# The second x set's mean square one GLU chunk later, with the first sigmoids ahead of its root

## The chip, the cores and the metric

The kernel runs on the 8 cores of one Trainium2 chip. Every core runs the same program on its own slice of the tokens and reads all the weights. The time is the device time of the slowest core, in microseconds (us); the cores do not talk to each other. The median of three runs before the change is 338.58 us (338.08 to 339.51).

## The reference, cut to what matters

One decoder layer in float32 for 512 prompt tokens and 8 sample tokens. Only the head of it matters here:

```
xn = rmsnorm(x, norm1_g)                       # x * rsqrt(mean(x*x) + EPS) * g
q, k, v, glu, gates = split(xn @ w_in)
u = glu_a * sigmoid(glu_b)                     # GLU
c = causal_dwconv(u_ext, conv_w, conv_b)       # 31 taps
attention (3 head groups), conv branch, gated merge, w_o, residual
h + square(relu(rmsnorm(h) @ w_ff1)) @ w_ff2
```

## The kernel before, in words

Each core owns 64 prompt tokens and one sample token. It holds x in two sets of 258 columns (`xn`, index 0 and 1; features lie on the partitions in 8 tiles). Set 0 holds the convolution's window and is read by the GLU chunks; set 1 holds the lines of keys and the core's own tokens and is read by the q, most k/v and the gate chunks.

The weights come in 75 chunks of 1 MB, in the order of the table `ORDER`: five GLU chunks (0 to 4), then q chunks (Q) and the last three GLU chunks in turn, the first k/v chunk (KV 0) as chunk 13, and later gates, convolution output, attention output, w_o and the MLP. Chunk c lies in one of five raw buffers (a sixth comes into use later); its load on SyncE's (SP's) queue waits until the chunk that last held the buffer is done. Chunks after Q and GLU are split: ScalarE (ACT) writes the rounded part (`w_high`, line 738), VectorE (DVE) the remainder (`w_low`, line 946), and TensorE (PE) multiplies high by high, low by high and high by low (lines 530, 531, 535). Of x the same split is made once for each set: `x_high` on ACT (line 779), `x_low` on DVE (line 950).

Each engine works through its own program in order. ACT and DVE run over the chunks with `jobs(e)`, then `later(e)`; both begin `jobs(e)` with a wait until PE has finished chunk e. PE has short jobs that stand between the two halves of a chunk (the table `AMID`) or behind it (`BEHIND`).

The RMSNorm of a set goes over three engines. ACT squares the 8 tiles (line 753). DVE sums them in two halves into `sq` (line 958). PE multiplies by a matrix of 1/D (line 602, the short job `x_mean`), so that every partition gets the mean. ACT takes the root as Ln and Exp (lines 742 and 744, `x_inverse_root`), for which the table set LN_EXP must be loaded. DVE scales xn (line 965, `x_scale`). GLU chunk 0 reads x without the root and is scaled behind it (lines 982, 983). The sigmoid of the gate half (line 774) needs the table set SIGMOID (line 926); DVE multiplies (line 971, `glu_gate`) into `u`. The sigmoid of chunk n waits for the product of chunk n-2.

PE accumulates in four banks in turn. The first half of GLU chunk 3 takes the bank that the first sigmoid of chunk 1 must have read (semaphore `sig_done`), its second half the bank that the product u of chunk 1 has read. From chunk 4 on DVE also does the convolution: for each of 8 tiles two products with the taps (line 1156) and a sum (line 1159).

Of the kernel before, what the change touches and what calls it, by code (L numbers as in the profile page):

```python
# [69 lines left out]
LN_EXP, SIGMOID = "natural_log_exp_and_others", "sigmoid_and_others"  # L70
CHUNK = 2048
HALF = 512
GLU, Q, KV, CONV, GATE, ATTN, MERGE, FF1, FF2 = "glu", "q", "kv", "conv_out", "gate", "attn_out", "w_o", "ff1", "ff2"
# [16 lines left out]
AT = {chunk: c for c, chunk in enumerate(ORDER)}  # L90
# [17 lines left out]
AMID = {c: [] for c in range(CHUNKS)}  # L108
BEHIND = {c: [] for c in range(CHUNKS)}
AMID[AT[GLU, 0, 0]] += [("x_mean", 0)]  # L110
AMID[AT[GLU, 2, 0]] += [("x_mean", 1)]
CACHE_T_AT = [KV_AT[_j] for _j in range(7, 11)]
for _p in range(PAIRS):
    BEHIND[CACHE_T_AT[_p]] += [("cache_t", _p)]
# [75 lines left out]
def build_step(nc, weights, xt, x_own, consts, norm1_gain, params, q_gain, cache_k, cache_v, state, y, k_out, v_out, u_out,  # L190
               k_copy, v_copy, state_copy):
    ctx = ExitStack()
    with ctx:
        def sem(name):
            return ctx.enter_context(nc.semaphore(name))
# [125 lines left out]
        def acc(*key):  # L321
            return ps[:, ACC[key] % ACC_BANKS, :]

        def aux(job):
            return ps[:, AUX_BANK + AUX[job] % 2, :]

        def by_tile(buffer):

            return buffer[:, :].rearrange("p (k t c) -> p k t c", k=KT, t=2)
# [35 lines left out]
        x_high_done, x_low_done = sem("x_high_done"), sem("x_low_done")  # L365
# [58 lines left out]
        def wait_aux(engine, job):  # L424
            engine.wait_ge(aux_full[AUX[job] % 2], AUX[job] // 2 + 1)
# [56 lines left out]
        def _(pe):  # L482
            def open_acc(*key):

                if ACC[key] >= ACC_BANKS:
                    pe.wait_ge(*acc_read(*ACC_ORDER[ACC[key] - ACC_BANKS]))
# [33 lines left out]
            def kv_chunk(c, j):  # L520

                x_set = int(j % G > 0)
                s = SPLIT_INDEX[c]
                w_high, w_low = by_tile(high[s % HIGH]), by_tile(low[s % LOW])
                pe.wait_ge(high_done, s + 1)
                for tile in range(2):
                    out = acc(KV, j, tile)[:, 0:XC]
                    open_acc(KV, j, tile)
                    for k in range(KT):
                        pe.matmul(out, w_high[:, k, tile, :], x_high[:, x_set, k, :], start=k == 0, stop=False)  # L530
                        pe.matmul(out, w_high[:, k, tile, :], x_low[:, x_set, k, :], start=False, stop=False)  # L531
                    if tile == 0:
                        pe.wait_ge(low_done, s + 1)
                    for k in range(KT):
                        mm = pe.matmul(out, w_low[:, k, tile, :], x_high[:, x_set, k, :], start=False, stop=k == KT - 1)  # L535
                    if tile == 0:
                        amid(c)
                mm.then_inc(chunk_done, 1)
# [143 lines left out]
            def amid(e):  # L682
                for job in AMID[e]:
                    short(job)
# [35 lines left out]
        def _(act):  # L720
# [19 lines left out]
            def inverse_root(dst, src, scale, ln, exp, n):  # L740

                act.activation(dst, src, ACT.Ln, scale=scale, bias=eps[0:dst.shape[0], :]).then_inc(ln, 1)  # L742
                act.wait_ge(ln, n)
                act.activation(dst, dst, ACT.Exp, scale=-0.5).then_inc(exp, 1)
# [10 lines left out]
            def x_inverse_root(i):  # L755
                wait_aux(act, ("x_mean", i))
                inverse_root(rstd[:, i, :], aux(("x_mean", i))[:, 0:XC], 1.0, x_ln, x_rstd, i + 1)
# [4 lines left out]
            def jobs(e):  # L762
# [11 lines left out]
                    act.activation(glu_sig[:, n % 2, :], b, ACT.Sigmoid).then_inc(sig_done, 1)  # L774
                if e in (2, 3):

                    i = 3 - e
                    act.wait_ge(x_norm, (i + 1) * KT)
                    act.activation(x_high[:, i, :, :], xn[:, i, :, :], ACT.Copy).then_inc(x_high_done, 1)
                if kind == Q and half == 1:  # L780
# [72 lines left out]
            def later(e):  # L853

                if e == CONV_SUM_AT[-1] + 1:

                    act.wait_ge(conv_sum, KT)
                    load_cache(cache_k)
                if e == 2:
                    act.dma_start(gain_q[:, :], q_gain).then_inc(gain_in, 16)  # L860
                    act.dma_start(mask, consts[:, 3 * P:]).then_inc(mask_in, 16)
                if e == Q_NORM_AT:

                    act.wait_ge(q_sum, G)
                    norms = stat[0:ROWS, Q_STAT:Q_STAT + G * HEADS]
                    inverse_root(norms, norms, 1.0 / E, q_ln, q_rstd, 1)
                if e == S_PV_AT + 1:
                    act.wait_ge(attn_done, 2 * PAIRS + 2)
                    act.activation(attn_high[:, :, :], attn[:, :, :], ACT.Copy).then_inc(attn_high_done, 1)
                if e == S_PROBS_AT - 1:  # L870
                    job = ("s_probs", 0)
                    wait_aux(act, job)
                    act.activation(s_prob_t[:, 0:2, :], aux(job)[:, 0:2 * HEADS], ACT.Copy).then_inc(s_probs_t, 1)
                    act.activation(s_prob_t[0:S_ROWS[2], 2, :], aux(job)[0:S_ROWS[2], 2 * HEADS:3 * HEADS], ACT.Copy).then_inc(s_probs_t, 1)
                if e == GATE_AT:
                    act.preload_act_table_set(SIGMOID)
                    act.wait_ge(gate_in, 2)
                    act.activation(gate_0[:, :, :], gate_0[:, :, :], ACT.Sigmoid).then_inc(gate_done, 1)
                if e == CONV_ACT_AT:
                    act.wait_ge(c_gain, 2)  # L880
                    act.activation(c_act[:, :, :], c_tiles, ACT.Sigmoid).then_inc(c_sig, 1)
                if e == CONV_ACT_AT + 1:
                    act.wait_ge(c_act_done, 1)
                    act.activation(c_high[:, :, :], c_act[:, :, :], ACT.Copy).then_inc(c_high_done, 1)
                if e == AT[CONV, 0, 0]:
                    act.preload_act_table_set(LN_EXP)
                if e == H_T_AT[0] - 1:
                    h_part(0)
                if ORDER[e][0] == KV:
                    j = ORDER[e][1]  # L890
                    p, g = j // G, j % G
                    wait_aux(act, ("k_mean", j))
                    if j >= 2:
                        act.wait_ge(k_done, j - 1)
                    inverse_root(rstd[:, j % 2, :], aux(("k_mean", j))[:, 0:XC], 1.0, k_ln, k_rstd, j + 1)
                    wait_aux(act, ("v_t", j))
                    if p >= 2:
                        wait_aux(act, ("pv", p - 2))
                    act.activation(v_tok[:, p % 2, g, :, :], aux(("v_t", j))[:, 0:2 * P], ACT.Copy).then_inc(v_tok_done, 1)
                if e in SCORES_AT:  # L900

                    p = SCORES_AT.index(e)
                    act.wait_ge(score_read, p + 1)
                    act.activation(score[:, :], score[:, :], ACT.Exp, scale=-1.0, bias=one(P_MIN + p),
                                   accum_out=one(P_SUM + p)).then_inc(exp_done, 1)
                if e == CONV_MEAN_AT:
                    act.wait_ge(c_centred, 1)
                    act.activation(c_sq[:, :], c_all[:, :], ACT.Square).then_inc(c_sq_done, 1)
                if e == S_SCORES_AT:
                    act.wait_ge(s_min, 1)  # L910
                    act.activation(s_prob[:, :], aux(("s_scores", 0))[0:HEADS, 0:S_ALL + G], ACT.Exp, scale=-1.0,
                                   bias=one(S_MIN, HEADS), accum_out=one(S_SUM, HEADS)).then_inc(s_exp, 1)
                for i in range(2):
                    if e == FF0 - 1 + i:
                        act.wait_ge(h_done, i + 1)
                        if i:
                            act.wait_ge(h_sq_done, i)
                        act.activation(h_sq[:, :], h[:, i * HALF:(i + 1) * HALF], ACT.Square,
                                       accum_out=one(H_SQ + i, ROWS)).then_inc(h_sq_done, 1)
# [2 lines left out]
            act.wait_ge(eps_done, 1)  # L922
            x_inverse_root(0)
            x_squares(1)
            x_inverse_root(1)
            act.preload_act_table_set(SIGMOID)
            for e in range(CHUNKS):
                jobs(e)
# [9 lines left out]
        def _(dve):  # L938
# [34 lines left out]
            def jobs(e):  # L973
# [14 lines left out]
                        glu_gate(n, a)  # L988
                if e == 0:
                    x_squares_sum(1)  # L990
                if e == 1:
                    x_scale(1)
                if e in (2, 3):
                    i = 3 - e
                    dve.wait_ge(x_high_done, e - 1)
                    left_over(x_low[:, i, :, :], xn[:, i, :, :], x_high[:, i, :, :], x_low_done)
                if e == AT[GLU, KT - 1, 0] + 1:

# [381 lines left out]
```

## Time and profile before

| | us |
|---|---|
| median of three runs | 338.58 (338.08 to 339.51) |
| the profiled execution's own time | 341.51 |
| span of its slowest core, core 5 | 339.7 |
| spans of the eight cores | 336.9, 337.3, 339.2, 339.3, 336.6, 339.7, 339.2, 334.9 |
| PE busy on core 5 | 313.7 (92%) |
| DVE busy | 240.8 (71%) |
| ACT busy | 190.2 (56%) |
| GpSimd (POOL) busy | 20.1 (6%) |
| moved by DMA | 92.65 MB, mean 273 GB/s |

The span runs from the first to the last instruction of a core; the profiled time adds what lies around it. Busy shares are means over stages with different limits, so each stage is to be read by itself. The mean granted TensorE clock was 0.980 of full speed on core 5, 0.984 on core 3 and 0.989 or 0.990 on the others.

### The profile page before, as it was taken

The page shows a single profiled execution, that of the slowest core. Times are in us where ns is not written, and L with a number is a line of the kernel's source. Part 1 is how long each engine was busy: PE and PEld are TensorE (multiplying, and loading weights), DVE is VectorE, ACT ScalarE, POOL GpSimd, SP SyncE. Part 2 cuts the span into 40 slices and gives each one's busy share as a digit, 9 for nine tenths or more (in the row PEclk, how much of TensorE's full clock was granted, in tenths as well). Part 3 has the DMA queues.
Part 4 walks back from the last instruction along what each step waited for, and adds up shares of the span by engine and source line. Part 5 has one row for each costly group of instructions (what it writes and reads, how often), then busy time and mean ns, then how long its engine had stood idle before and what let it go on. Part 6 is the DMA issues. An engine that isn't in the chain of part 4 may idle for free.

```text
span 339.7 us, 4636 instructions; the slowest of 8 cores (334.9 to 339.7 us)
## 1 busy us (share of the span) xinstructions
PE 313.7 (92%) x1787; PEld 228.9 (67%) x1787; DVE 240.8 (71%) x229; ACT 190.2 (56%) x231; POOL 20.1 (6%) x32
## 2 busy tenths in 40 slices
PE   0897999999699999999999999997899999998986
PEld 0797857767478999999987675543456655654543
DVE  1564799996995456364466569976797987777775
ACT  3224410346255456456467597555599976777751
POOL 2000030033002002002202000000000000000000
PEclk9997999999979999999999999999699999999999
DMA  5999998999999999652999999999999999999951
GB/s 120 312 312 332 331 326 283 294 277 283 270 269 289 244 252 264 180 159 84 231 269 247 228 260 276 292 314 342 334 326 341 341 300 352 334 327 342 335 208 31
DMA packets 16479, 92.65 MB, mean 273 GB/s; under 512 B 2278, under 2 KB 4647, under 8 KB 6474
## 3 DMA queue, kind: packets, MB, share of 16 engines
q1 hardware_dynamic: 14844, 89.47, 86.9%
q10 hardware_dynamic: 1102, 1.76, 2.4%
q0 software_dynamic: 512, 1.13, 1.1%
q8 instruction: 14, 0.23, 0.3%
q14 instruction: 7, 0.06, 0.1%
HBM read 91.22 MB, written 8.06 MB: 292 GB/s over the span
## 4 chain that ended last, share of the span: by engine, by line
PE 42%; DMA 25%; DVE 15%; issue 7%; ACT 7%; SPq 3%; DVEq 0%; ACTq 0%
DMA w_raw<-weights 13%; DMA w_raw_x_low<-weights 8%; PE ps L535 6%; PE ps L530 6%; PE ps L531 6%; PE ps L583 5%; DVE w_low L946 5%; DVE prod L1156 5%; PE ps L578 5%; PE ps L579 5%; DMA xn<-xt 4%; ACT w_high L738 2%; PE ps L617 2%; PE ps L697 2%; DVE c_all L1159 1%
## 5 line engine op out<-in xcount | busy, mean ns | idle before, releaser
L946 DVE TENSOR_TENSOR w_low<-w_raw,w_high 128x2048 fp32r<-128x2048 f32 x54 | 123.4, 2290 | 17.1 <-ACT w_high L738 9.5
L738 ACT ACTIVATE w_high<-w_raw 128x2048 fp32r<-128x2048 f32 x54 | 103.1, 1912 | 23.3 <-DMA w_raw<-weights 20.4
L530 PE MATMUL ps<-x_high,w_high 128*128 128x258 f32 x192 | 49.7, 296 | 0.0
L531 PE MATMUL ps<-x_low,w_high 128*128 128x258 f32 x192 | 47.3, 283 | 0.0
L530 PEld LDWEIGHTS ps<-x_high,w_high 128*128 128x128 f32 x192 | 36.4, 189 | 0.8 <-issue 0.6
L531 PEld LDWEIGHTS ps<-x_low,w_high 128*128 128x128 f32 x192 | 36.4, 189 | 0.6 <-issue 0.5
L515 PEld LDWEIGHTS ps<-xn,w_raw 128*128 128x128 f32 x224 | 32.5, 197 | 2.4 <-issue 1.6
L515 PE MATMUL ps<-xn,w_raw 128*128 128x158 f32 x224 | 33.5, 309 | 0.1
L742 ACT ACTIVATE rstd<-ps,stat 128x258 f32<-128x258 f32 x14 | 6.7, 479 | 42.5 <-PE ps L617 35.4
L578 PE MATMUL ps<-w_high,h_high 128*65 128x512 f32 x64 | 26.4, 413 | 3.1 <-DVE h_low L950 3.1
L535 PE MATMUL ps<-x_high,w_low 128*128 128x258 f32 x192 | 27.1, 284 | 0.3 <-DVE w_low L946 0.3
L579 PE MATMUL ps<-w_high,h_low 128*65 128x512 f32 x64 | 26.1, 408 | 0.0
L578 PE MATMUL ps<-w_high,hid_high 128*65 128x512 f32 x64 | 25.2, 394 | 0.0
L579 PE MATMUL ps<-w_high,hid_low 128*65 128x512 f32 x64 | 25.1, 392 | 0.0
L535 PEld LDWEIGHTS ps<-x_high,w_low 128*128 128x128 f32 x192 | 24.8, 189 | 0.5 <-DVE w_low L946 0.5
L554 PE MATMUL ps<-w_raw,xn 128*65 128x512 f32 x48 | 21.6, 592 | 0.0
L946 DVE TENSOR_TENSOR w_low<-w_raw_x_low,w_high 128x2048 fp32r<-128x2048 f32 x8 | 18.3, 2283 | 2.7 <-ACT w_high L738 2.5
L583 PE MATMUL ps<-w_low,h_high 128*65 128x512 f32 x64 | 18.3, 409 | 1.1 <-DVE w_low L946 1.1
L1156 DVE TENSOR_TENSOR prod<-u,par 128x1024 f32<-128x1024 f32 (+1 forms) x16 | 19.0, 1226 | 0.1
L738 ACT ACTIVATE w_high<-w_raw_x_low 128x2048 fp32r<-128x2048 f32 x8 | 15.4, 1920 | 6.0 <-DMA w_raw_x_low<-weights 6.0
L583 PE MATMUL ps<-w_low,hid_high 128*65 128x512 f32 x64 | 17.5, 396 | 1.1 <-DVE w_low L946 1.1
L1159 DVE TENSOR_REDUCE c_all<-prod 128x64 f32<-128x1984 f32 x8 | 17.8, 2220 | 0.3
(171 smaller groups left out, 431.6 us busy)
## 6 DMA issues: line engine op xcount, KB each, us to landing
w_raw<-weights SPq DMA_DIRECT2D x67, 1024.0 KB, 12.9
w_raw_x_low<-weights SPq DMA_DIRECT2D x8, 1024.0 KB, 13.6
xn<-xt SPq DMA_DIRECT2D x4, 516.0 KB, 10.4
k_copy<-cache_k SPq DMA_DIRECT2D x8, 256.0 KB, 10.3
v_copy<-cache_v SPq DMA_DIRECT2D x8, 256.0 KB, 13.4
k_copy<-cache_k SPq DMA_DIRECT2D x4, 255.5 KB, 9.8
v_copy<-cache_v SPq DMA_DIRECT2D x4, 255.5 KB, 12.6
w_raw<-weights SPq DMA_DIRECT2D x2, 256.0 KB, 8.5
```

Source lines behind the costliest of these rows:

```text
L515: mm = pe.matmul(acc(GLU, n, tile)[:, 0:GLU_N], w[:, k, tile, :], x, start=k == 0, stop=k == KT - 1)
L530: pe.matmul(out, w_high[:, k, tile, :], x_high[:, x_set, k, :], start=k == 0, stop=False)
L531: pe.matmul(out, w_high[:, k, tile, :], x_low[:, x_set, k, :], start=False, stop=False)
L535: mm = pe.matmul(out, w_low[:, k, tile, :], x_high[:, x_set, k, :], start=False, stop=k == KT - 1)
L554: mm = pe.matmul(out, xn[:, 1, k0 + k, OWN_AT:OWN_AT + ROWS], w[:, k, :], start=half == 0 and k == 0, stop=half == 1 and k == 3)
L578: pe.matmul(out, rows_high[:, k0 + k, :], w_high[:, k, :], start=first and k == 0, stop=False)
L579: pe.matmul(out, rows_low[:, k0 + k, :], w_high[:, k, :], start=False, stop=False)
L583: mm = pe.matmul(out, rows_high[:, k0 + k, :], w_low[:, k, :], start=False, stop=last and k == 3)
L738: act.activation(high[s % HIGH][:, :], raw[b][:, :], ACT.Copy).then_inc(high_done, 1)
L946: dve.tensor_tensor(low[s % LOW][:, :], raw[RAW_BUFFER[c][0]][:, :], high[s % HIGH][:, :].bitcast(F32), ALU.subtract).then_inc(low_done, 1)
L1156: dve.tensor_tensor(prod[:, :, t0:t0 + taps], windows(u[:, t, u0:u0 + OWN], taps), by_tap, ALU.mult).then_inc(prod_done, 1)
L1159: dve.tensor_reduce(c_tiles[:, t, 0:OWN], prod[:, :, :], AX.X, ALU.add).then_inc(conv_sum, 1)
```

## The change

The mean of set 1 (`x_mean`, 1) moves from the middle of GLU chunk 2 to the middle of GLU chunk 3. ACT no longer takes its root ahead of the loop: it loads SIGMOID right behind the squares and does the sigmoids of chunks 0, 1 and 2 first. The root stands in `later(2)`, between a load of LN_EXP and one of SIGMOID. DVE scales set 1 at chunk 2 in place of 1. The two splits of x change places: set 0 at chunk 2, set 1 at chunk 3. The k/v chunks wait for both low parts of x.

```
-AMID[AT[GLU, 2, 0]] += [("x_mean", 1)]
+AMID[AT[GLU, 3, 0]] += [("x_mean", 1)]
@@ kv_chunk (PE)
+                pe.wait_ge(x_low_done, 2)
                 pe.wait_ge(high_done, s + 1)
@@ jobs (ACT)
                 if e in (2, 3):
-                    i = 3 - e
+                    i = e - 2
                     act.wait_ge(x_norm, (i + 1) * KT)
                     act.activation(x_high[:, i, :, :], xn[:, i, :, :], ACT.Copy).then_inc(x_high_done, 1)
@@ later (ACT)
                 if e == 2:
+                    act.preload_act_table_set(LN_EXP)
+                    x_inverse_root(1)
+                    act.preload_act_table_set(SIGMOID)
                     act.dma_start(gain_q[:, :], q_gain).then_inc(gain_in, 16)
@@ ahead of ACT's loop
             x_squares(1)
-            x_inverse_root(1)
             act.preload_act_table_set(SIGMOID)
@@ jobs (DVE)
-                if e == 1:
+                if e == 2:
                     x_scale(1)
                 if e in (2, 3):
-                    i = 3 - e
-                    dve.wait_ge(x_high_done, e - 1)
+                    i = e - 2
+                    dve.wait_ge(x_high_done, i + 1)
                     left_over(x_low[:, i, :, :], xn[:, i, :, :], x_high[:, i, :, :], x_low_done)
```

In three places the order of the instructions shows it. The lines of the changed kernel stand 1 to 5 higher than those of the kernel before. First ACT, from the squares of set 1 to the split of x, before:

```order
L753 ACTIVATE x_sq<-xn 128x258 x8
L742 ACTIVATE rstd<-ps,stat 128x258
L744 ACTIVATE rstd<-rstd 128x258
L926 ACT_TABLE_LOAD
L774 ACTIVATE glu_sig<-glu_sig 128x158
L774 ACTIVATE glu_sig<-ps 128x158 x2
L779 ACTIVATE x_high<-xn 128x2064
L860 DMA gain_q<-q_gain 65x192
L861 DMA cst<-consts 128x768
L774 ACTIVATE glu_sig<-ps 128x158
L779 ACTIVATE x_high<-xn 128x2064
```

and now:

```order
L754 ACTIVATE x_sq<-xn 128x258 x8
L930 ACT_TABLE_LOAD
L775 ACTIVATE glu_sig<-glu_sig 128x158
L775 ACTIVATE glu_sig<-ps 128x158 x2
L780 ACTIVATE x_high<-xn 128x2064
L862 ACT_TABLE_LOAD
L743 ACTIVATE rstd<-ps,stat 128x258
L745 ACTIVATE rstd<-rstd 128x258
L864 ACT_TABLE_LOAD
L865 DMA gain_q<-q_gain 65x192
L866 DMA cst<-consts 128x768
L775 ACTIVATE glu_sig<-ps 128x158
```

The root (Ln, Exp) has moved behind three sigmoids and one of the two x_high copies, which is now set 0's, and stands between two more table loads. Next DVE, from the first product u to the first product of the convolution (`prod`), before:

```order
L971 TENSOR_TENSOR u<-u,glu_sig 128x158
L971 TENSOR_TENSOR u<-ps,glu_sig 128x158
L965 SCALAR_TENSOR_TENSOR xn<-xn,gain_61,rstd 128x258 x8
L971 TENSOR_TENSOR u<-ps,glu_sig 128x158
L950 TENSOR_TENSOR x_low<-xn,x_high 128x2064
L971 TENSOR_TENSOR u<-ps,glu_sig 128x158
L950 TENSOR_TENSOR x_low<-xn,x_high 128x2064
L971 TENSOR_TENSOR u<-ps,glu_sig 128x158
L1156 TENSOR_TENSOR prod<-u,par 128x64x16
```

and now:

```order
L975 TENSOR_TENSOR u<-u,glu_sig 128x158
L975 TENSOR_TENSOR u<-ps,glu_sig 128x158 x2
L969 SCALAR_TENSOR_TENSOR xn<-xn,gain_61,rstd 128x258 x8
L954 TENSOR_TENSOR x_low<-xn,x_high 128x2064
L975 TENSOR_TENSOR u<-ps,glu_sig 128x158
L954 TENSOR_TENSOR x_low<-xn,x_high 128x2064
L975 TENSOR_TENSOR u<-ps,glu_sig 128x158
L1160 TENSOR_TENSOR prod<-u,par 128x64x16
```

The product of chunk 2 now stands ahead of the scaling, and the first x_low behind the scaling is set 0's, whose x_high was copied long before. Last PE in chunks 2 and 3, as the difference (`w_raw_51` holds chunk 2, `w_raw_52` chunk 3; each half of a chunk is 8 matmuls):

```order
-L515 MATMUL ps<-xn,w_raw_51 128x158 x8
-L602 MATMUL ps<-sq,cst 128x258 x2
-L515 MATMUL ps<-xn,w_raw_51 128x158 x8
-L515 MATMUL ps<-xn,w_raw_52 128x158 x16
+L515 MATMUL ps<-xn,w_raw_51 128x158 x16
+L515 MATMUL ps<-xn,w_raw_52 128x158 x8
+L603 MATMUL ps<-sq,cst 128x258 x2
+L515 MATMUL ps<-xn,w_raw_52 128x158 x8
```

The two matmuls of the mean have moved back by one chunk, or 16 matmuls.

## Rows read from the trace of the kernel before

**Rows 1.** The chain of waits, core 5: start us, us, piece.
```profile
10.13 14.74 DMA xn<-xt
...
26.27 1.91 DVE sq L958
28.23 0.72 PE ps L602 x2
...
29.91 1.28 ACT L926
...
71.36 2.21 DVE w_low L946
73.62 1.23 PE ps L535 x8
...
204.60 14.89 DMA w_raw<-weights
```

**Rows 2.** Windows of core 5: stretch, its us, each engine's busy us, clock, DMA.
```profile
28.20:42.30 14.10, 14.07 (x85) 13.32 (x86) 8.87 (x15) 7.25 (x10) 0.00 (x0) 0.88 1.01 333
42.30:73.60 31.30, 31.04 (x150) 20.08 (x148) 30.96 (x27) 8.08 (x10) 2.87 (x2) 1.00 0.96 297
94.20:192.00 97.80, 97.53 (x730) 87.95 (x731) 55.99 (x71) 55.42 (x89) 9.02 (x18) 0.98 0.85 224
204.60:239.00 34.40, 30.41 (x134) 16.36 (x132) 27.21 (x24) 22.15 (x16) 0.56 (x1) 0.98 0.99 308
```

**Rows 3.** Timeline of ACT, core 5: start us, us, instruction [idle before <-releaser].
```profile
28.96 0.48 ACT L742 ACTIVATE rstd<-ps,stat 128x258 f32<-128x258 f32 x1 [2.73 <-PE ps L602]
29.48 0.42 ACT L744 ACTIVATE rstd<-rstd 128x258 f32<-128x258 f32 x1
...
31.21 0.34 ACT L774 ACTIVATE glu_sig<-glu_sig 128x158 f32<-128x158 f32 x1
...
35.45 1.93 ACT L779 ACTIVATE x_high<-xn 128x2064 fp32r<-128x2064 f32 x1 [2.65 <-DVE xn L965]
```

**Rows 4.** Timeline of DVE, core 5.
```profile
31.68 0.32 DVE L971 TENSOR_TENSOR u<-u,glu_sig 128x158 f32<-128x158 f32 x1 [3.50 <-ACT glu_sig L774]
...
32.15 3.26 DVE L965 SCALAR_TENSOR_TENSOR xn<-xn,gain,rstd 128x258 f32<-128x258 f32 x8
35.33 0.32 DVE L971 TENSOR_TENSOR u<-ps,glu_sig 128x158 f32<-128x158 f32 x1
37.40 2.31 DVE L950 TENSOR_TENSOR x_low<-xn,x_high 128x2064 fp32r<-128x2064 f32 x1 [1.76 <-ACT x_high L779]
39.63 0.32 DVE L971 TENSOR_TENSOR u<-ps,glu_sig 128x158 f32<-128x158 f32 x1
...
42.31 1.22 DVE L1156 TENSOR_TENSOR prod<-u,par 128x1024 f32<-128x1024 f32 x1
```

**Rows 5.** Timeline of PE on core 3, whose phase is core 5's.
```profile
25.86 0.60 PE L602 MATMUL ps<-sq,cst 128*128 128x258 f32 x2
...
31.84 8.84 PE L515 MATMUL ps<-xn,w_raw 128*128 128x158 f32 x64 [0.79 <-ACT glu_sig L774]
...
70.19 0.69 PE L530 MATMUL ps<-x_high,w_high 128*128 128x258 f32 x1
...
73.58 1.23 PE L535 MATMUL ps<-x_high,w_low 128*128 128x258 f32 x8 [0.91 <-DVE w_low L946]
```

**Rows 6.** The load of chunk 3 on core 5: its issue, and us from issue to landing.
```profile
L441 SPq DMA_DIRECT2D w_raw<-weights x1: 448/448/448, 10.8 to 10.8; - x1
...
DMA to landing us min/median/max: 17.3/17.3/17.3
```

**Rows 7.** Timeline of PE, core 5: two waits.
```profile
28.23 0.70 PE L602 MATMUL ps<-sq,cst 128*128 128x258 f32 x2 [1.92 <-DVE sq L958]
...
94.25 1.15 PE L617 MATMUL ps<-sq,cst 128*128 128x258 f32 x2 [3.60 <-DVE s_q L1015]
```

**Rows 8.** Timeline of PE, core 6: the first of these waits.
```profile
28.27 0.70 PE L602 MATMUL ps<-sq,cst 128*128 128x258 f32 x2 [2.62 <-DVE sq L958]
```

**Rows 9.** Window of core 6, in the columns of rows 2.
```profile
28.20:42.30 14.10, 13.23 (x86) 11.82 (x87) 8.84 (x16) 7.23 (x10) 0.00 (x0) 1.00 1.00 330
```

More of the change, by code:

```diff
@@ L110 @@
 AMID[AT[GLU, 0, 0]] += [("x_mean", 0)]
-AMID[AT[GLU, 2, 0]] += [("x_mean", 1)]
+AMID[AT[GLU, 3, 0]] += [("x_mean", 1)]
 CACHE_T_AT = [KV_AT[_j] for _j in range(7, 11)]
@@ L524, in kv_chunk @@
                 w_high, w_low = by_tile(high[s % HIGH]), by_tile(low[s % LOW])
+                pe.wait_ge(x_low_done, 2)
                 pe.wait_ge(high_done, s + 1)
@@ L775, in jobs @@
                 if e in (2, 3):
-                    i = 3 - e
+                    i = e - 2
                     act.wait_ge(x_norm, (i + 1) * KT)
@@ L859, in later @@
                 if e == 2:
+                    act.preload_act_table_set(LN_EXP)
+                    x_inverse_root(1)
+                    act.preload_act_table_set(SIGMOID)
                     act.dma_start(gain_q[:, :], q_gain).then_inc(gain_in, 16)
@@ L924, in _ @@
             x_squares(1)
-            x_inverse_root(1)
             act.preload_act_table_set(SIGMOID)
@@ L990, in jobs @@
                     x_squares_sum(1)
-                if e == 1:
+                if e == 2:
                     x_scale(1)
                 if e in (2, 3):
-                    i = 3 - e
-                    dve.wait_ge(x_high_done, e - 1)
+                    i = e - 2
+                    dve.wait_ge(x_high_done, i + 1)
                     left_over(x_low[:, i, :, :], xn[:, i, :, :], x_high[:, i, :, :], x_low_done)
```

## Prediction

> **What bounds the kernel now.** I read the chain of waits first, since it names the engine that sets the end in each stretch. On core 5 it starts with the transfer of x set 1, which lands at 24.87 us, goes through the squares, DVE's sum, PE's mean, the root and the load of the SIGMOID table, and then stays on DVE up to the first `w_low`, at whose end PE starts KV 0's first low matmul at 73.62 us [rows 1]. Behind that it runs on PE, and from 204.60 us on it is mostly transfers of weights that were issued when a `w_low` freed a buffer [rows 1].
>
> The windows say the same. From 42.3 to 73.6 us DVE is busy 30.96 of 31.30 us: whatever makes the first convolution product start earlier moves the whole stretch. PE is as busy there on core 5 (31.04 us), so I looked for PE's waits on another core of the same phase [rows 2]: on core 3 PE has worked its way to KV 0 at 70.19 us and waits 0.91 us for `w_low` [rows 5]. So DVE is the bound of that stretch, and PE has 0.91 us to spare. From 94.2 to 192 us PE is busy 97.53 of 97.80 us and the DMA share is 0.85: what PE gets earlier it keeps. From 204.6 us on the DMA share is 0.99 [rows 2]; the loads are gated by buffers, so an earlier start of the stage is an earlier start of its transfers.
>
> The last view is the timeline of ACT and DVE between 28 and 43 us. There DVE stands still for 3.50 us (root and table load) and for 1.76 us (it has just scaled set 1 and waits until ACT has copied the same set to x_high) [rows 4]. Both waits are touched by the change.
>
> **The change part by part**, on core 5's clock.
>
> *When the root is ready.* The squares end where DVE's second sum begins, at 26.27; the sum ends at 28.18 [rows 1]. Now the load of SIGMOID comes right behind the squares: 26.27 + 1.28 = 27.55. In the rows the first u product starts 31.68 - 31.21 = 0.47 us behind the first sigmoid [rows 3, 4], which gives 28.0; DVE is free at 28.2, so the products of chunks 0 and 1 run from 28.2 to 28.7 (they are 0.24 apart: two of them from 31.68 to 32.15). The sigmoid of chunk 2 waits for the first product and for chunk 2. PE ends the first half of chunk 2 at 25.86 [rows 5]. A chunk takes 8.84 / 2 = 4.4 us there, a half 2.2, so with nothing between the halves chunk 2 is done at 28.1. The sigmoid stands at 28.5 to 28.8, the copy of x_high set 0 (1.93 us [rows 3]) ends at 30.7, and the load of LN_EXP at 32.0.
>
> *Is the mean there by then?* PE goes into chunk 3 at 28.15: its weights land at 10.8 + 17.3 = 28.1 [rows 6], and the sigmoid of chunk 1 is read at about the same time. First half to 30.35. The mean's two matmuls cost 0.60 + 0.72 [rows 1, 5], so it is ready at 31.7, 0.3 us ahead of the table. So ACT's table sets the root: Ln starts at 32.0, and Exp ends 29.48 + 0.42 - 28.96 = 0.94 us later [rows 3]. DVE scales set 1 at 33.0 in place of 32.15: **0.85 us later**. DVE stands idle from 29.2 on, longer than before, with nothing else in its order that it could do.
>
> *What DVE then saves.* From the start of the scaling to the first convolution product it took 42.31 - 32.15 = 10.16 us [rows 4]. Now: scaling 35.33 - 32.15 = 3.18, x_low set 0 without a wait 39.63 - 37.40 = 2.23 (its x_high has been there since 30.7), one u product 0.23 (39.63 to the next x_low), x_low set 1 2.23, another product 0.23. That is 8.10 us. x_high set 1 starts as the scaling ends, at 36.2, and is done at 38.2, before DVE asks for it at 38.65. So the wait of 1.76 us is covered by the other set's x_low, and a product is out of the way: **2.06 us less**.
>
> *The sum*: +0.85 - 2.06 = **-1.2 us** at the first convolution product (41.1 in place of 42.31), and, as DVE never waits up to 73.6 us, at KV 0's first low matmul (72.4).
>
> *Table loads.* Two more at 1.28 us. The one of LN_EXP is in the sum. The second, of SIGMOID, ends at 34.2, where ACT has only the small sigmoid of chunk 3 to do before 36.2; it is covered by DVE's scaling, with 1.7 us to spare and 0.4 more behind the copy. In the trace the load at 29.91 ends at 31.19 and the sigmoid starts at 31.21, so a load costs its 1.28 and no more [rows 1, 3].
> The Trainium skill (ScalarE: Activation LUTs, "What ACT_TABLE_LOAD costs") puts every switch of the set at about 2.66 us, 1.28 of load and 1.38 of drain. By that page, as an estimate, the sum would be +0.2. The trace agrees with the 1.28 and shows 0.02 us, not 1.38, up to the next instruction.
>
> *PE.* The wait for DVE's sum (1.92 us on core 5, 2.62 on core 6 [rows 7, 8]) and that for the first sigmoid (0.79 [rows 5]) go. On core 3's clock chunk 4 ended at 31.84 + 8.84 = 40.7; now it ends at 28.15 + 8.84 + 1.3 = 38.3, 2.4 us earlier. Q chunks need scaled set 1, ready at 36.2: no wait. All GLU and Q chunks up to KV 0 keep this lead, but it buys nothing: KV 0's first low matmul waits for `w_low`, so the wait there grows from 0.91 to 0.91 + 2.4 - 1.2 = 2.1 us. The earlier chunks free their buffers earlier, which makes DMA no worse. The added wait for `x_low_done` costs nothing: 40.9 us against 67.8. The two small DMAs behind the root on ACT's queue stood beside the copy of 35.45 [rows 3]; now they go out beside or behind the load that ends at 34.2, so none is later.
>
> So -1.2 us on the span, 339.7 to 338.5; the profiled execution's own time 341.51 becomes 340.3. The median of the runs stood 2.9 us below the profiled time, so the median becomes 338.58 - 1.2 = **337.4 us**. A measurement of this kernel can tell about 0.5% (1.7 us) from no change: the likeliest result is a small gain below that line.
>
> **The rivals.**
>
> *A. PE's longer wait at KV 0 lowers its clock (slower side).* Core 5 waited 1.92 us at 28.23 and then had a mean clock of 0.88 over 14.1 us [rows 2, 7], which is 1.7 us of PE's time at full clock lost. Core 6 waited 2.62 us at the same place and kept 1.00 [rows 8, 9]. So a wait of about two microseconds sometimes costs the clock. At 28 us the loss was hidden by PE's slack. At KV 0 it is not: from there the chain is PE's. On a core that gets it the sum is -1.2 + 1.7 = +0.5, and the slowest core decides: 339.1 us. It decides from a wait somewhere near 2 us. Against: of the two cores read, the one with the longer wait kept the clock. 20%.
>
> *B. The transfers at the end take it back.* The DMA share is 0.99 from 204.6 us and core ends spread from 334.9 to 339.7. If the weights come at the chip's rate and not by buffers, an earlier start is lost: 338.6 us. For it: nothing in the chain but transfers of 14.89 us there [rows 1]. Against: the share is 0.85 up to 192 us, so no backlog is carried in [rows 2]. 17%.
>
> *C. A table load costs more behind a long copy.* In the rows the load stands behind a short Exp; the new one stands behind the 1.93 us copy of x_high. If ACT lost as much again as the load's 1.28 us there, the root and all behind it would be 1.3 us later: 338.7 us, and a gap would stand around the load. Against: nothing of the kind around the load in rows 1 and 3. 4%.
> The Trainium skill's rule named above (ScalarE: Activation LUTs, "What ACT_TABLE_LOAD costs") would give such a gap, of 1.38 us, and an estimate of 338.8 us.
>
> *D. More than the sum.* On cores where PE's lead and earlier loads count as well, up to PE's full 2.4 us: 336.2 us. It would need PE, and not DVE, to bound up to KV 0, against rows 2 and 5; but a change of core phases at the end may do the same. 12%.
>
> Forecast (within 0.7 us of 337.4): 47%.
>
> **How the numbers follow.** Likeliest 337.4. Range 335.9 to 339.6: from D with the spread of the runs (0.5 us down) to A with the same up. Faster by over 0.5% (under 336.9): D and, with the spread of a median, a third of the forecast: 0.28. Slower by over 0.5% (over 340.3): part of A, if several cores lose the clock more than once, or a lasting shift in the tail: 0.08. Within: 0.64.
>
> **What would show it.** In the profile of the changed kernel: sigmoids from 27.6 us; a table load that starts at 30.7 and Ln at 32.0 right behind it, with the mean ready before; scaling at 33.0; x_low twice with only one u product between and no wait; the first convolution product at 41.1; PE's wait for `w_low` at KV 0 of about 2.1 us and the low matmul at 72.4. The prediction is wrong if Ln waits for PE's mean (chunk 3 late), if DVE waits for x_high, if 1.2 us at 72.4 is gone at 94 or 192 us, or if the clock in 72 to 78 us is under 1.00 on the slowest core.

## The result: 0.4% slower

Over twenty runs of each kernel, the changed kernel's median is 340.0 us against 338.56, a ratio of 1.004 with a 95% interval of 1.0027 to 1.0053: +1.4 us (0.9 to 1.8). The forecast was -1.2 us, and the range ended at 339.6. By the bound of 0.5% set in the prediction, this is still "within". Ratios, here and below, leave out executions in which one die or both ran at a lower clock, so that those of e4, e6, e7 and e8 rest on three to five executions of the version each.

The profiled execution of the changed kernel took 338.9 us, the shortest of its twenty, and that of the kernel before 341.51, which is 2 us above the longest of its first three; their spans (337.1 and 339.7 us) say nothing of the change. I therefore compare distances within a core. The zero is the end of ACT's last square of x set 1, since ahead of it the two programs are the same. Each number is the median of the eight cores; in brackets stands the range of the changed kernel.

| us | before | after |
|---|---|---|
| end of the squares to the first convolution product | 16.07 | 14.96 (14.80 to 16.41) |
| first product to the first `w_low` | 28.97 | 29.90 (29.88 to 29.94) |
| PE's wait ahead of KV 0's first low matmul | 0.91 | 3.33 (3.25 to 3.34) |
| that matmul to DVE's third sum for q | 10.36 | 11.86 (11.68 to 13.10) |
| end of the squares to that sum | 57.73 | 59.41 |
| end of the squares to the SIGMOID load near 195 us | 169.58 | 171.11 |

Each of the first four lines is a step of the prediction. The first came out as forecast, the second was forecast as unchanged, the third as 2.1 us, the fourth as unchanged.

**ACT and DVE in 24 to 46 us.** Timeline of ACT in the changed kernel, core 2 (its slowest), against [rows 3]:

```profile
24.75 1.28 ACT L930 ACT_TABLE_LOAD   x1
26.04 0.34 ACT L775 ACTIVATE glu_sig<-glu_sig 128x158 f32<-128x158 f32 x1
...
27.61 0.30 ACT L775 ACTIVATE glu_sig<-ps 128x158 f32<-128x158 f32 x1 [1.05 <-PE ps L515]
27.81 1.92 ACT L780 ACTIVATE x_high<-xn 128x2064 fp32r<-128x2064 f32 x1
29.74 1.28 ACT L862 ACT_TABLE_LOAD   x1
31.04 0.47 ACT L743 ACTIVATE rstd<-ps,stat 128x258 f32<-128x258 f32 x1
```

The load of LN_EXP stands directly behind the copy and Ln directly behind the load, 0.02 us later: nothing waited for the mean, and no gap stands around the load. DVE on the same core, against [rows 4]:

```profile
32.00 3.27 DVE L969 SCALAR_TENSOR_TENSOR xn<-xn,gain,rstd 128x258 f32<-128x258 f32 x8 [3.66 <-ACT rstd L745]
35.19 2.30 DVE L954 TENSOR_TENSOR x_low<-xn,x_high 128x2064 fp32r<-128x2064 f32 x1
37.41 0.31 DVE L975 TENSOR_TENSOR u<-ps,glu_sig 128x158 f32<-128x158 f32 x1
37.64 2.29 DVE L954 TENSOR_TENSOR x_low<-xn,x_high 128x2064 fp32r<-128x2064 f32 x1
...
40.09 2.28 DVE L1160 TENSOR_TENSOR prod<-u,par 128x1024 f32<-128x1024 f32 x2
...
44.75 3.37 DVE L1160 TENSOR_TENSOR prod<-u,par 128x1024 f32<-128x1024 f32 x2
```

From scaling to first product it took 8.09 us, where 8.10 was worked out and 10.16 stood before; neither x_low waits. But look at the last line: the second pair of products took 3.37 us, not 2.28. Core 0 shows what stood beside it. First GpSimd, then DVE, in the changed kernel:

```profile
43.53 1.26 POOL L1204 TENSOR_TENSOR q_tok<-q_tok,gain_q 65x512 f32<-65x512 f32 x1 [4.26 <-ACT q_tok L761]
```

```profile
43.54 2.34 DVE L1160 TENSOR_TENSOR prod<-u,par 128x1024 f32<-128x1024 f32 x1
```

and the same product of DVE in the kernel before, core 0:

```profile
46.70 1.23 DVE L1156 TENSOR_TENSOR prod<-u,par 128x1024 f32<-128x1024 f32 x1
```

GpSimd's multiply began 0.01 us ahead of the product, and the product took 1.1 us longer. On all eight cores the two start within 0.07 us of each other. On five of them the first product is the long one, as here. On cores 2, 3 and 6 the first product keeps its time, the multiply takes about 1.1 us longer, and then the second product (128x960) does. Core 2, GpSimd and then DVE:

```profile
44.75 2.35 POOL L1204 TENSOR_TENSOR q_tok<-q_tok,gain_q 65x512 f32<-65x512 f32 x1 [4.26 <-ACT q_tok L761]
```

```profile
44.75 1.23 DVE L1160 TENSOR_TENSOR prod<-u,par 128x1024 f32<-128x1024 f32 x1
45.90 2.23 DVE L1160 TENSOR_TENSOR prod<-u,par 128x960 f32<-128x960 f32 x1
```

Either way DVE loses about 1.1 us. In the kernel before, the multiply came later and it was GpSimd that waited. Core 0, GpSimd and then DVE:

```profile
47.99 2.13 POOL L1200 TENSOR_TENSOR q_tok<-q_tok,gain_q 65x512 f32<-65x512 f32 x1 [4.34 <-ACT q_tok L760]
```

```profile
46.70 2.30 DVE L1156 TENSOR_TENSOR prod<-u,par 128x1024 f32<-128x1024 f32 x2
49.03 2.22 DVE L1159 TENSOR_REDUCE c_all<-prod 128x64 f32<-128x1984 f32 x1
```

The multiply began about 1 us ahead of the end of the pair of products and took 2.13 us in place of 1.26; the products kept their time, and so did the sum `c_all` beside which the rest of it ran. PE's lead has carried the multiply forward: from the end of the squares to its start it is 22.2 us before and 19.6 after in the median, 2.6 us less, while DVE's products come only 1.1 us earlier.

**PE at KV 0.** Timeline of PE in the changed kernel, core 2, against the last of [rows 5]:

```profile
72.31 2.09 PE L536 MATMUL ps<-x_high,w_low 128*128 128x258 f32 x8 [3.29 <-DVE w_low L950]
```

and PE's windows there (stretch, its us, PE busy us, clock, DMA share, GB/s):

```profile
70.00:72.00 2.00, 0.00 (x0) 1.00 0.96 340
72.00:74.00 2.00, 1.69 (x8) 0.51 1.06 246
74.00:76.00 2.00, 2.00 (x13) 0.63 0.98 278
76.00:78.00 2.00, 2.00 (x17) 1.00 0.95 283
```

PE stood for 3.29 us and then worked at half clock (1.2 GHz) for more than 3 us; the eight matmuls took 2.09 us, and 1.23 in [rows 5]. All eight cores show the lower clock, with a mean of 0.72 or 0.86 over 68 to 80 us; in the kernel before it is 1.00 on all.

**The stages behind.** Windows of core 2 in the changed kernel, in the columns of [rows 2] and against its last three lines:

```profile
42.30:69.80 27.50, 26.72 (x140) 18.70 (x138) 27.16 (x22) 7.40 (x10) 2.35 (x1) 1.00 0.99 314
100.00:190.00 90.00, 89.78 (x695) 82.51 (x694) 48.26 (x61) 50.48 (x84) 9.01 (x18) 1.00 0.81 220
205.00:240.00 35.00, 30.80 (x139) 17.48 (x137) 28.25 (x24) 23.62 (x17) 0.56 (x1) 0.99 1.00 310
```

DVE is the full engine up to the first `w_low` and PE from 100 to 190 us, as before. So a delay at the third sum for q has nowhere to be made good.

### The profile page after: what moved, and what is told of

Same layout as the page of the kernel before. It is cut to its first block, busy times and chain, and to the rows that moved or that the text cites. A ratio compares the mean times of both kernels' runs of the same rounds, so it can differ in the third digit from the quotient of the medians.

```text
span 337.1 us, 4638 instructions; the slowest of 8 cores (334.7 to 337.1 us)
## 1 busy us (share of the span) xinstructions
PE 311.5 (92%) x1787; PEld 229.9 (68%) x1787; DVE 241.8 (72%) x229; ACT 192.7 (57%) x233; POOL 20.9 (6%) x32
## 4 chain that ended last, share of the span: by engine, by line
PE 63%; DVE 15%; DMA 11%; issue 6%; ACT 3%; SPq 0%; DVEq 0%; ACTq 0%
PE ps L584 11%; PE ps L579 10%; PE ps L580 10%; PE ps L536 7%; PE ps L531 6%; PE ps L532 6%; DVE prod L1160 5%; DMA w_raw<-weights 4%; DMA w_raw_x_low<-weights 4%; DVE w_low L950 4%; PE ps L515 3%; DMA xn<-xt 3%; PE ps L636 2%; PE ps L698 2%; PE ps L618 1%
## 5 line engine op out<-in xcount | busy, mean ns | idle before, releaser
L531 PE MATMUL ps<-x_high,w_high 128*128 128x258 f32 x192 | 51.0, 301 | 0.0
L532 PE MATMUL ps<-x_low,w_high 128*128 128x258 f32 x192 | 48.3, 288 | 0.0
L531 PEld LDWEIGHTS ps<-x_high,w_high 128*128 128x128 f32 x192 | 37.5, 195 | 0.8 <-issue 0.6
L532 PEld LDWEIGHTS ps<-x_low,w_high 128*128 128x128 f32 x192 | 37.4, 195 | 0.6 <-issue 0.5
L515 PEld LDWEIGHTS ps<-xn,w_raw 128*128 128x128 f32 x224 | 30.6, 189 | 1.6 <-issue 1.6
L536 PE MATMUL ps<-x_high,w_low 128*128 128x258 f32 x192 | 28.0, 290 | 3.3 <-DVE w_low L950 3.3
L515 PE MATMUL ps<-xn,w_raw 128*128 128x158 f32 x224 | 30.9, 296 | 0.0
L536 PEld LDWEIGHTS ps<-x_high,w_low 128*128 128x128 f32 x192 | 25.6, 195 | 3.5 <-DVE w_low L950 3.5
L1160 DVE TENSOR_TENSOR prod<-u,par 128x1024 f32<-128x1024 f32 (+1 forms) x16 | 19.9, 1283 | 0.1
```

The lines of the kernel that those rows point to most:

```text
L515: mm = pe.matmul(acc(GLU, n, tile)[:, 0:GLU_N], w[:, k, tile, :], x, start=k == 0, stop=k == KT - 1)
L1160: dve.tensor_tensor(prod[:, :, t0:t0 + taps], windows(u[:, t, u0:u0 + OWN], taps), by_tap, ALU.mult).then_inc(prod_done, 1)
```

## The experiments

**Theory 1**: the change does what was forecast, and two things take the gain away: GpSimd's multiply falls on a product (0.93 us of DVE), and the longer wait at KV 0 halves PE's clock on a path that is PE's from there. **Theory 2**: the clock is an onlooker, and the time goes to the later root, the table loads or the tail of transfers.

Ratios are to the kernel before on the same chip, with 95% intervals; stage times are those of the table above.

### e1: GpSimd's multiply held

```diff
+            pool.wait_ge(prod_done, 4)
             query_gain(0)
```

> Theory 1: the changed kernel loses in two places, by GpSimd's multiply of q_tok, which now falls on a convolution product of DVE (0.94 us of DVE), and by TensorE's clock, which falls after the 3.3 us wait for the first w_low (1.4 us or more). This kernel holds the multiply until two tiles' products are done. From the first convolution product to the first w_low DVE then takes 29.0 us in place of 29.9, and TensorE waits 2.4 us. If the clock falls all the same, the time is 0.9 us under the changed kernel's: 339.1; if it holds on all cores, 337.7. Theory 2 (the later root, the table loads and the tail of transfers cost the time, not the clock): 340.0, as the stretch is not what decides.

Ratio 0.9987 (0.9967 to 1.0006), between the two numbers given (1.0016 and 0.9975). The stretch from first product to first `w_low` is 28.83 us, so the 1.1 us are gone. And this run holds a comparison inside itself: the wait at KV 0 was 2.2 to 2.3 us (1.8 on cores 4 and 7), and four cores (0, 1, 6, 7) kept their clock, while four (2, 3, 4, 5) lost it. Core 0, then core 2, the first low matmuls:

```profile
72.59 1.22 PE L536 MATMUL ps<-x_high,w_low 128*128 128x258 f32 x8 [2.23 <-DVE w_low L950]
```

```profile
72.53 1.22 PE L536 MATMUL ps<-x_high,w_low 128*128 128x258 f32 x8 [2.23 <-DVE w_low L950]
```

their windows of PE:

```profile
72.00:76.00 4.00, 3.41 (x28) 1.00 0.93 229
```

```profile
72.00:76.00 4.00, 3.46 (x21) 0.73 0.93 258
```

and DVE's third sum for q:

```profile
82.94 0.68 DVE L1008 TENSOR_REDUCE stat<-q_sq 65x8 f32<-65x512 f32 x1 [2.61 <-ACT q_sq L761]
```

```profile
84.39 0.68 DVE L1008 TENSOR_REDUCE stat<-q_sq 65x8 f32<-65x512 f32 x1 [2.62 <-ACT q_sq L761]
```

The same wait to the hundredth, the same start within 0.06 us, and 1.5 us between them 10 us later: 10.35 or 10.37 us on the four cores with full clock, 11.86 to 11.88 on the others. That is the price of the clock here.

### e2: the wait filled

```diff
                     if tile == 0:
+                        if j == 0:
+                            pe.wait_ge(x_ln, 2)
+                            for _ in range(24):
+                                pe.matmul(ps[:, AUX_BANK + 1, 0:XC], w_high[:, 0, 0, :], x_high[:, 0, 0, :], start=True, stop=True)
                         pe.wait_ge(low_done, s + 1)
```

> 24 extra matmuls whose result nobody reads (0.12 us each, 2.9 us) stand in TensorE's wait for the first w_low; all else is as in the changed kernel. Theory 1: granted clock 1.00 from 70 to 78 us on all cores, 10.4 us from the first low matmul to DVE's third sum for q as in the kernel before (11.7 to 13.1 in the changed kernel), and 340.0 - 1.5 = 338.5 us. Theory 2: the clock does not matter there, 340.0 us.

Ratio 1.0005 (0.9986 to 1.0024), where 338.5 us is 0.9998 and Theory 2's 340.0 is 1.0043, outside the interval. PE's timeline on core 2 shows the extra matmuls and what is left of the wait; below it the window:

```profile
68.94 3.09 PE L537 MATMUL ps<-x_high,w_high 128*128 128x258 f32 x24
...
72.44 1.22 PE L540 MATMUL ps<-x_high,w_low 128*128 128x258 f32 x8 [0.41 <-DVE w_low L954]
```

```profile
68.00:80.00 12.00, 11.59 (x77) 1.00 0.97 281
```

Clock 1.00 and 10.35 to 10.37 us to the third sum on all eight cores, while DVE's stretch is still 29.89. Work whose result nobody reads made the kernel faster (1.0040 without it). It is the clock, and not the wait itself.

### e3: both

```diff
+            pool.wait_ge(prod_done, 4)
             query_gain(0)
@@ and e2's loop
+                            for _ in range(17):
```

> GpSimd's multiply held as in e1 and 17 extra matmuls in the wait, which is then 2.4 us. Theory 1: both losses gone, the forecast of -1.2 us comes out: 337.4 us (ratio 0.9965 to the kernel before). Theory 2: 339 to 340 us.

Ratio 0.9964 (0.9941 to 0.9986): 337.3 us on the scale of 338.56. With both losses gone, the forecast of 337.4 comes out, within an interval of 0.8 us either way. End of squares to the third sum is 56.34 against 57.73, stretch 28.82, clock 1.00.

### e4: a convolution sum behind the first w_low

```diff
-CONV_SUM_AT = [4, 5, 6, 8, 9, 10, 12, 14]
+CONV_SUM_AT = [4, 5, 6, 8, 9, 11, 12, 14]
+            pool.wait_ge(prod_done, 4)
             query_gain(0)
```

> GpSimd's multiply held as in e1, and the sixth tile's convolution sum of DVE (4.7 us) stands behind the first w_low (chunk 11) in place of ahead of it (chunk 10); no extra matmuls. Theory 1, with DVE's order as the bound ahead of the first w_low: TensorE does not wait there, keeps its lead of 2.4 us and its clock, and the time is 336.2 us. If DVE becomes the bound right behind (second w_low later than TensorE needs it), 337.5. Theory 2: 339 to 340 us.

Ratio 0.9903 (0.9874 to 0.9932), 335.3 us: a larger gain than the 336.2 worked out, though that lies inside the interval. PE's wait ahead of the first low matmul of KV 0 is gone on all cores, and the third sum comes at 54.73 us in place of 59.41 (53.7 to 54.4 on cores 0, 1, 2 and 5; 55.1 to 55.9 on the others, where PE waits 0.9 to 1.7 us for the second `w_low`). DVE's order ahead of the first `w_low` was what kept PE's lead from counting.

### e5 and e9: the multiply moved in the kernel before

```diff
@@ e5, the kernel before
+            pool.wait_ge(q_sum, 1)
             query_gain(0)
```

> The kernel BEFORE, with one thing changed: GpSimd's first multiply of q_tok waits until DVE's first sum for q, so that it runs beside a convolution product in place of a sum. Theory 1 (the two slow each other when the operation of DVE is a product): DVE takes 29.9 us in place of 28.97 from the first product to the first w_low, TensorE's wait there grows from 0.9 to 1.85 us, and the time rises by 0.9 us (ratio 1.003), more if the clock falls on some cores (1.5 us each). Theory 2 (a longer product had another cause in the changed kernel): 28.97 us and ratio 1.000.

A miss: ratio 1.0005 (0.9984 to 1.0026), stretch 28.82 us, nothing lost. DVE, then GpSimd, core 0 of e5:

```profile
49.79 2.28 DVE L1156 TENSOR_TENSOR prod<-u,par 128x1024 f32<-128x1024 f32 x2
```

```profile
49.96 3.24 POOL L1200 TENSOR_TENSOR q_tok<-q_tok,gain_q 65x512 f32<-65x512 f32 x1 [8.27 <-DVE stat L1004]
```

The two did overlap, but here it was GpSimd that took 3.24 us in place of 1.3, waiting for both products, and the products kept their 2.28; so on all eight cores. "They slow each other" was wrong; hence Theory 3, the one that starts first keeps its speed, and e9:

```diff
@@ e9, the kernel before
+            pool.wait_ge(conv_sum, 2)
             query_gain(0)
```

> The kernel BEFORE, with GpSimd's first multiply of q_tok held until the second tile's convolution sum, so that it starts half a microsecond AHEAD of DVE's next product (in e5 it started 0.17 us behind one, took 3.24 us itself and the product kept its 2.28). Theory 3: of the two the one that starts first keeps its speed and the other waits. Then the product pair takes about 3.1 us or more in place of 2.28 and the stretch from first product to first w_low 29.7 us or more in place of 28.97, TensorE's wait grows by as much, and the ratio is 1.002 to 1.004. Theory 2 (the longer product of the changed kernel had another cause): 28.97 us and 1.000.

Core 0 of e9, DVE and GpSimd:

```profile
51.59 2.99 DVE L1156 TENSOR_TENSOR prod<-u,par 128x1024 f32<-128x1024 f32 x2
```

```profile
51.17 1.26 POOL L1200 TENSOR_TENSOR q_tok<-q_tok,gain_q 65x512 f32<-65x512 f32 x1 [8.90 <-DVE c_all L1159]
```

Now GpSimd is first and takes 1.26 us, to 52.43; the products take 2.99. The stretch is 29.66 us (+0.69), PE's wait 1.60, the ratio 1.0022 (1.0000 to 1.0043). Theory 3 holds in both orders for each single instruction, though the cost in time is not clear of none. Who comes first does not settle the whole: in e5 the multiply began 0.17 us behind the first product and waited for both, while on cores 2, 3 and 6 of the changed kernel it began within 0.03 us of the first and got in ahead of the second (so too on cores 4 and 6 of e2, 0.40 us behind the first). What decides that, no run here shows.

The Trainium skill (SBUF — State Buffer, "SBUF: two separate sides") has this as its rule: a GpSimd operation that reads SBUF and a VectorE operation with two SBUF inputs contend for one pair of ports, and whichever starts first holds it for the whole instruction. The single instructions agree: whichever started first kept its 1.26 us (GpSimd) or 1.23 us (a product). By that rule the sum with one input should be untouched, and the 2.22 us of `c_all` beside the multiply agree.

### e6 and e7: what the moved sum does alone

e6 is the kernel before and e7 the changed kernel, each with e4's line of CONV_SUM_AT and nothing else.

> The kernel BEFORE, with the sixth tile's convolution sum moved behind the first w_low, as in e4, and nothing else. If the gain of e4 (ratio 0.990) is that sum's place alone, 0.990 to 0.993 again. If, as theory 1 says, TensorE had only 0.9 us to gain there in the kernel before and needs the change's lead for the rest, the third sum for q comes 0.9 us earlier and the ratio is 0.9975.

> The changed kernel with the sixth tile's convolution sum moved as in e4, without the hold on GpSimd's multiply. Theory 1: DVE loses 0.94 us in the product, but TensorE no longer waits for it at the first w_low, so the loss is off the path there: clock 1.00 from 68 to 80 us, and a ratio of 0.990 to 0.993, hardly above e4. If DVE is the bound right behind, 0.94 us more than e4: 0.993.

e6: 0.9951 (0.9935 to 0.9968), third sum at 56.58 us, 1.15 earlier; more than the 0.9 worked out, but half of e4's gain. e7: 0.9910 (0.9886 to 0.9935), which cannot be told from e4. Its third sum comes at 54.74 us, as in e4 (54.73), but that agreement of medians is chance. In e7 every core waits 0.85 to 0.91 us for DVE's second `w_low`; PE on core 0:

```profile
79.65 1.23 PE L536 MATMUL ps<-x_high,w_low 128*128 128x258 f32 x8 [0.88 <-DVE w_low L950]
```

Cores 1, 2 and 5 of e4 and all eight of e8 (below) do not wait there. From first product to third sum it is 39.0 us on those three cores and 39.9 us on all eight of e7. So the loss to GpSimd is off the path at the first `w_low` and costs 0.9 us at the second; in the ratios of e4 and e7 that does not show. The change itself, e7 against e6, brings 56.58 - 54.74 = 1.84 us at the third sum.

### e8, e10 and e11: the other wait

Every core of the kernel before waits 3.60 to 3.64 us ahead of the second k/v mean [rows 7], and every one shows a lower clock over 92 to 100 us, 0.57 to 0.79 in the mean. In the changed kernel it is the same (3.59 to 3.63 us, 0.58 to 0.79); in e4 and e7 too, but for one core of e4 with 2.53 us, and the clock is 0.67 to 0.98. The edit fills that wait:

```diff
                 elif kind == "k_mean":
+                    if i == 1:
+                        for _ in range(24):
+                            pe.matmul(ps[:, SCORE_BANK, 0:XC], x_high[:, 0, 0, 0:P], x_high[:, 0, 0, :], start=True, stop=True)
                     out = open_aux(job)
```

> e4 and 24 extra matmuls (2.9 us, result not read) in TensorE's later wait of 2.5 to 3.6 us ahead of the second k/v mean, behind which every core showed half clock in every kernel so far (clock 0.67 to 0.98 in 92 to 100 us in e4). If the clock there costs time on the path, as theory 1 says of the first wait: clock 1.00 there and 1 to 1.5 us less than e4, ratio about 0.987. If that stretch has slack: as e4, 0.990.

> The kernel BEFORE with 24 extra matmuls, whose result is not read, in TensorE's wait of 3.6 us at 94 us, as in e8. If the half clock behind that wait is on the path in any kernel: clock 1.00 in 92 to 100 us, 1.3 us less, ratio 0.995 to 0.996. If it was on the path in e4 only: 1.000.

> The kernel BEFORE with the moved convolution sum (e6) and the extra matmuls (e10), so e8 without the change under study and without the hold on GpSimd. If the change itself brings 1 to 2 us once TensorE neither waits nor slows (stage times of e4 and e6: 54.7 against 56.6 us from the squares to the third sum for q), this is 0.991 and e8, at 0.986, stays the faster by 1.9 us. If the change brings nothing: 0.986 as well.

e10, the kernel before with the fill alone: 0.9970 (0.9946 to 0.9994). The window of PE on core 5, e10 and then the kernel before:

```profile
92.00:100.00 8.00, 6.89 (x51) 1.00 0.99 277
```

```profile
92.00:100.00 8.00, 5.75 (x30) 0.79 0.94 272
```

The second mean starts at the same distance (67.98 against 67.99 us), and the SIGMOID load near 195 us 1.65 us sooner: the gain arises behind the wait, where the clock is the only difference that I know of. e8, the changed kernel with e4's two edits and this one: **0.9857 (0.9836 to 0.9878)**, 4.8 us under the kernel before and the fastest version here. e11, the same without the change under study and without the hold: 0.9931 (0.9900 to 0.9962). Between them lie 2.5 us, where 1.9 was worked out; their intervals are 0.7 and 1.0 us either way.

## Why the prediction was wrong, step by step

*When the root is ready*: right on five of eight cores. Worked out: scaling 6.8 us behind the squares (33.0 - 26.23); on the five cores that reach the first product within 15.0 us it is 6.7 to 6.9, on core 2 it is 7.3. One thing was missing: the sigmoid of chunk 2 now stands ahead of the root and waits for PE, so where PE is late with chunk 2, the root is late. Core 5 of the changed kernel:

```profile
28.88 0.30 ACT L775 ACTIVATE glu_sig<-ps 128x158 f32<-128x158 f32 x1 [2.10 <-PE ps L515]
```

Three of eight cores lost 0.3 to 1.5 us so (15.33, 15.37 and 16.41 in place of 14.8 to 15.0). On core 5 PE's 16 matmuls of chunk 0 had taken 3.74 us, against 2.32 on core 3; why PE was late is not shown.

*Is the mean there*: right; Ln never waited for it. *What DVE then saves*: right, 2.07 of 2.06 us. *Table loads*: right, 1.28 us each; Rival C did not occur.

*The sum* is the first step that failed: "as DVE never waits up to 73.6 us", the 1.2 us were carried to KV 0 unchanged. DVE indeed did not wait, but one of its products took 1.1 us longer, as GpSimd's multiply had moved with PE's lead and not with DVE's. I had read GpSimd's queue only for the DMA of its gain, not for what its multiply would stand beside, although the trace of the kernel before has the sign of it: the multiply took 2.09 to 2.13 us on seven cores and 1.50 on core 5, where 1.26 is its time alone. The stretch grew by 0.9 us on all cores, so at the first low matmul only 0.2 us of the 1.2 were left (16.07 + 31.30 against 14.96 + 32.24).

*PE*: the wait was put at 2.1 us and became 3.33. 0.93 of the difference is GpSimd's again; the rest is that PE's lead was some 2.6 us, not 2.4, and DVE's gain 1.1, not 1.2. In that lead the mean's four matmuls took 1.03 us, where 0.60 + 0.72 had been added up.

*Rival A* is what happened, together with GpSimd's loss, without which its 339.1 us fell 0.9 short. That the forecast left PE's clock out of the sum is the second step that failed, and the rival's chance of 20% was the worst number of the prediction. It was judged by two waits at another place, 1.92 us with a loss and 2.62 without. (All eight cores of that trace wait there, 0.44 to 2.62 us, and only core 5 lost its clock; core 4 also waited 1.92 us and kept 1.00.) At 3.3 us, eight of eight cores lost the clock; at 1.8 to 2.3 us (e1), four of eight. Even with the wait as forecast, one of eight cores losing 1.5 us can set the time of a program whose time is its slowest core: the rival should have been the forecast. Its price of 1.7 us was near: 1.3 to 1.5 us on six cores and 2.6 to 2.7 on cores 1 and 3, whose half clock lasted longer. [Rows 7] had a third witness that I left out of the weighing: the wait of 3.60 us at 94 us is followed by half clock on every core.

The sum by the medians of the steps is -1.11 to the first product, +0.93 for GpSimd and +1.50 for the clock: +1.3 us. The median of the whole distance to the third sum is higher, 59.41 - 57.73 = +1.68 us; two cores paid 2.6 us or more for the clock and three came late to the first product. The time rose by 1.4.

The range's lower end, 335.9, does not follow from its own sum, which gives 336.2 - 0.5 = 335.7; it played no part.

*Rival B*, that the transfers take an earlier start back, is refuted. The distance from the squares to the SIGMOID load near 195 us, against the kernel before, and the ratio's gain in us:

| us | after | e1 | e2 | e3 | e4 | e5 | e6 | e7 | e8 | e9 | e10 | e11 |
|---|---|---|---|---|---|---|---|---|---|---|---|---|
| at the SIGMOID load | +1.5 | -0.7 | +0.9 | -1.0 | -3.0 | +0.4 | -1.5 | -3.3 | -4.9 | +0.5 | -1.7 | -2.3 |
| time | +1.4 | -0.4 | +0.2 | -1.2 | -3.3 | +0.2 | -1.7 | -3.0 | -4.8 | +0.7 | -1.0 | -2.3 |

What is won or lost there reaches the end whole, within the intervals of 0.4 to 1.1 us; only e2's two numbers differ by slightly more (0.7, with an interval of 0.6).

Two things stay open. Which of two equal waits costs the clock (cores 0 and 2 of e1, cores 4 and 5 of the kernel before) no run here tells. And e4, e6 and e8 brought 0.5 to 0.9 us more than was worked out; part may be the idle time of DVE ahead of the third sum, which I had not followed further.

## What to carry to other kernels

A gain ahead of a join is worth only what the later of the two sides gets; the other side's lead turns into a longer wait, and on TensorE a wait may have a second cost, as the clock can fall on the path behind it (here 1.5 us behind a wait of 2.2 us, on half of the cores). So when an edit lets TensorE run ahead, ask where it will stand next and for how long, and either move work of the engine it waits for behind the join (e4) or give it matmuls to do (e2, e10). And where one engine is pulled forward more than another, go through what each third engine will now stand beside.

## What the runs showed of the hardware

A GpSimd multiply of 65x512 with two inputs and a DVE product with two inputs exclude each other; the instruction that started first kept its time: DVE 2.34 us in place of 1.23 when 0.01 us behind (core 0, changed kernel), GpSimd 3.24 in place of 1.26 when 0.17 us behind the first of two products (e5), where it waited for both. On three cores of the changed kernel it got in between the two products. What decides between the two is open. A DVE sum with one input kept its 2.22 us beside the multiply. The wait showed as a longer duration, not as idle time. Half clock followed eight of eight waits of 3.3 us (changed kernel), eight of eight of 3.6 us (kernel before) and four of eight of 1.8 to 2.3 us (e1), and none of the waits at KV 0 of up to 1.62 us in the kernel before, e2, e5 and e9; at 28 us a wait of 1.92 us was followed by it and one of 2.62 was not [rows 7 to 9]. 24 extra matmuls in the wait, into a PSUM bank not in use at that time, kept the clock at 1.00 on all eight cores (e2, e8, e10, e11), and no run shows another cost of them.
